# First-quarter gates spread over 24 expert_u tiles instead of 16, with a first part eight tiles shorter

**Profile.** The page is one execution under the profiler, slowest core; times in us unless marked ns, Lnnn a source line. Parts: engine busy times, 40 slices in busy tenths (PEclk is TensorE's granted clock), DMA queues, the critical chain, the costliest instruction groups (busy, mean ns, idle before and its releaser), DMA issues.

```text
span 2782.7 us, 55108 instructions
## 1 busy us (share of the span) xinstructions
PE 2531.5 (91%) x21740; PEld 1998.6 (72%) x21740; DVE 2204.3 (79%) x4401; ACT 876.6 (31%) x1447; POOL 1149.2 (41%) x699
## 2 busy tenths in 40 slices
PE   6987989899987999999889998899988999998898
PEld 4935868489976777777557554699966777775565
DVE  1625252479997999999999795389997999999987
ACT  3322222144411333333223322444302333332233
POOL 3500000067953554566334100459733454564332
PEclk8967979999999999999999999999999999999999
DMA  6333221134566999999679324335677999997786
GB/s 260 124 136 123 101 86 64 62 112 156 175 236 218 360 358 339 359 349 360 236 251 383 136 69 152 106 115 183 211 241 294 354 362 335 352 358 279 249 323 262
DMA packets 177596, 641.96 MB, mean 231 GB/s; under 512 B 20512, under 2 KB 22560, under 8 KB 177184
## 3 DMA queue, kind: packets, MB, share of 16 engines
q1 hardware_dynamic: 103712, 371.41, 38.0%
q0 software_dynamic: 73728, 268.47, 26.4%
HBM read 637.96 MB, written 1.84 MB: 230 GB/s over the span
## 4 chain that ended last, share of the span: by engine, by line
PE 47%; DVE 39%; DMA 6%; issue 3%; ACT 2%; POOL 1%; SPq 1%; ACTq 0%; DVEq 0%
PE banks L1442 12%; PE banks L1512 9%; DVE split L2032 7%; DVE rows L2051 7%; PE banks L1125 5%; DVE picks L2058 5%; DVE hot_i L2003 4%; PE banks L1383 4%; PE banks L1521 4%; PE banks L1197 3%; DVE hot_g L2013 3%; DMA ring<-in_e_v 2%; DVE gated L2025 2%; DVE hot_j L2007 2%; DMA ring<-in_w_tiles 2%
## 5 line engine op out<-in xcount | busy, mean ns | idle before, releaser
L1442 PE MATMUL banks<-h_parts,split 128*128 128x256 f32 (+1 forms) x6144 | 824.7, 293 | 11.1 <-POOL h_parts L738 9.8
L1442 PEld LDWEIGHTS banks<-h_parts,split 128*128 128x128 f32 x6144 | 787.3, 191 | 15.3 <-issue 9.1
L721 POOL TENSOR_TENSOR split<-ring,split 128x1024 fp32r<-128x1024 f32 x128 | 341.4, 2685 | 704.4 <-ACT split L793 703.9
L731 POOL DMA_INDIRECT rows<-in_e_v,row_at x256 | 374.0, 1461 | 396.4 <-DVE picks L2058 364.7
L1512 PE MATMUL banks<-split,coef_parts 128*128 128x512 f32 x1920 | 483.4, 404 | 37.7 <-DVE coef_parts L2042 37.7
L731 POOL DMA_INDIRECT rows<-in_u_rows,row_at x256 | 348.9, 1363 | 402.3 <-DVE dots L2051 382.4
L793 ACT ACTIVATE split<-ring 128x1024 fp32r<-128x1024 f32 x416 | 436.0, 1049 | 80.2 <-DMA ring<-in_e_u 40.5
L1512 PEld LDWEIGHTS banks<-split,coef_parts 128*128 128x128 f32 x1920 | 361.0, 193 | 119.7 <-DVE coef_parts L2042 40.1
L2032 DVE TENSOR_TENSOR split<-ring,split 128x1024 fp32r<-128x1024 f32 x288 | 352.9, 1226 | 29.2 <-ACT split L793 28.6
L1521 PE MATMUL banks<-ring,coef_whole 128*128 128x512 f32 x768 | 348.3, 596 | 11.1 <-DMA ring<-in_e_v 11.0
L2058 DVE SCALAR_TENSOR_TENSOR picks<-rows,row_gate,picks 128x1024 f32<-128x1024 f32 x252 | 317.2, 1276 | 2.2 <-DMA rows<-in_e_v,row_at 2.2
(11 more groups left out here) (281 smaller groups left out, 2802.9 us busy)
## 6 DMA issues: line engine op xcount, KB each, us to landing
ring<-in_e_u SPq DMA_DIRECT2D x256, 512.0 KB, 5.5
ring<-in_e_v SPq DMA_DIRECT2D x256, 512.0 KB, 4.8
ring<-in_w_tiles SPq DMA_DIRECT2D x167, 512.0 KB, 4.4
arena<-in_w_tiles SPq DMA_DIRECT2D x9, 512.0 KB, 16.5
rows<-in_u_rows,row_at POOLq DMA_INDIRECT x256, 7.2
rows<-in_e_v,row_at POOLq DMA_INDIRECT x256, 6.2
smallm<-in_w_tiles SPq DMA_DIRECT2D x4, 512.0 KB, 9.0
x_sb<-in_x_t SPq DMA_DIRECT2D x2, 768.0 KB, 6.7
```

Of the source, the lines that this page charges most:

```text
L721: pool.tensor_tensor(split[:, (2 * p_ + 1) * D:(2 * p_ + 2) * D], ring[:, r * D:(r + 1) * D], split[:, 2 * p_ * D:(2 * p_ + 1) * D].bitcas ...
L731: pool.indirect_dma_start(row_slot(n), None, table, bass.IndirectOffsetOnAxis(ap=row_at[:, s:s + 1], axis=0))\
L1442: mm = pe.matmul(out, part(e, x, c * P, (c + 1) * P), hp4[:, y, c, t0:], start=(c == 0 and x == 0 and y == 0), stop=(c == DC - 1 and x == 1))
```

**Starting point.**

- profiled execution: 2784.59 us, span 2782.7 us
- busy, share of the span: PE 91%, VectorE 79%, GpSimd 41%, ScalarE 31%
- 750 to 782 us (end of the first part, layer 0): PE 30.75, VectorE 29.62, GpSimd 31.39 of 32 us
- 800 to 820 us (16 gate tiles): PE 16.74, VectorE 19.45, GpSimd 7.57 of 20 us
- 876 to 884 us (turn to the `v` tiles): PE 0, VectorE 0 of 8 us; granted clock 0.50
- first gate product, layer 0 and 1: 786.18 and 1998.64 us
- first `v` product, layer 0 and 1: 884.85 and 2096.63 us
- start of one gate's products to start of the tile behind them: 797.59 to 798.00 us

**Task.**

```python
def block(xb):
    q = (xb @ wq).reshape(P, PEER_HEADS, 2, D_HALF)
    s = jnp.einsum('phcd,ckd->phck', q, sk)
    sv, si = lax.top_k(s, PEER_TOPK)                       # per half: 16 of 128 keys
    cand = (sv[:, :, 0, :, None] + sv[:, :, 1, None, :])   # 256 candidates
    fv, fi = lax.top_k(cand, PEER_TOPK)                    # 16 of them
    eidx = jnp.take_along_axis(cidx, fi, axis=-1)
    gate = jax.nn.softmax(fv, axis=-1)
    ue, ve = eu[eidx], ev[eidx]
    act = jax.nn.gelu(jnp.einsum('phkd,pd->phk', ue, xb))
    return jnp.einsum('phk,phkd->pd', gate * act, ve)
```

**Patch.** Eight `u` tiles move from the first part behind it. The 32 gates and 24 context rows that stood beside 16 whole tiles now stand beside 24: eight whole tiles with one gate each, twelve whole ones with two or one, and four split ones of kind D with two or one. GpSimd makes rests for 56 tiles, not 64, and VectorE for four more. The transposes of the routes stay three tiles before the end of the first part, so eight tiles earlier. With `TAIL = 0` the new branches for whole tiles in the first part are never taken.

```diff
--- before.py
+++ after.py
@@ -120,30 +120,33 @@
 
 
 
-U_START = JQ + JQ // 2
+U_START = JQ + JQ // 4
 START = [("q", j) for j in range(16)] + [("u", j) for j in range(U_START)]
 N_START = len(START)
 ROUTED = N_START - 3
+TAIL = 0
 
 
 class Phase:
 
 
 
-    def __init__(self, first, bodies, what, kind, gates, uq, u0, vq, gq, rows):
+    def __init__(self, first, bodies, what, kind, gates, uq, u0, vq, gq, g0, rows):
         self.first, self.bodies, self.what, self.kind, self.gates = first, bodies, what, kind, gates
-        self.uq, self.u0, self.vq, self.gq, self.rows = uq, u0, vq, gq, rows
+        self.uq, self.u0, self.vq, self.gq, self.g0, self.rows = uq, u0, vq, gq, g0, rows
         self.n_u, self.n_v, self.n_g = what.count("u"), what.count("v"), sum(gates)
 
 
 PHASES = (
-    Phase(64, 4, "uuuu", "NNNN", (2, 2, 2, 2), 1, 16, None, 0, (1, 2, 1, 2)),
-    Phase(80, 16, "vuvu", "DDND", (0, 1, 0, 1), 2, 0, 0, 1, (1, 1, 2, 1)),
-    Phase(144, 16, "vuvu", "DDND", (0, 1, 0, 1), 3, 0, 1, 2, (1, 1, 2, 1)),
-    Phase(208, 8, "vvvv", "DDND", (1, 1, 1, 1), None, 0, 2, 3, (1, 1, 1, 1)),
-    Phase(240, 8, "vvvv", "DDND", (0, 0, 0, 0), None, 0, 3, None, (1, 1, 2, 1)),
+    Phase(56, 2, "uuuu", "NNNN", (1, 1, 1, 1), 1, 8, None, 0, 0, (2, 1, 2, 1)),
+    Phase(64, 3, "uuuu", "NNNN", (2, 1, 2, 1), 1, 16, None, 0, 8, (1, 1, 1, 1)),
+    Phase(76, 1, "uuuu", "DDDD", (2, 2, 1, 1), 1, 28, None, 0, 26, (0, 0, 0, 0)),
+    Phase(80, 16, "vuvu", "DDND", (0, 1, 0, 1), 2, 0, 0, 1, 0, (1, 1, 2, 1)),
+    Phase(144, 16, "vuvu", "DDND", (0, 1, 0, 1), 3, 0, 1, 2, 0, (1, 1, 2, 1)),
+    Phase(208, 8, "vvvv", "DDND", (1, 1, 1, 1), None, 0, 2, 3, 0, (1, 1, 1, 1)),
+    Phase(240, 8, "vvvv", "DDND", (0, 0, 0, 0), None, 0, 3, None, 0, (1, 1, 2, 1)),
 )
-KIND = "P" * N_START + "".join(p.kind * p.bodies for p in PHASES)
+KIND = "P" * (N_START - TAIL) + "N" * TAIL + "".join(p.kind * p.bodies for p in PHASES)
 N_U = NK
 N_ROWS = 2 * SLOTS
 FIRST_DOTS = 104
@@ -737,7 +740,7 @@
                     pool.wait_ge(hi_h, DC * l + c + 1)
                     pool.tensor_tensor(hp4[:, 1, c], ph[:, c], hp4[:, 0, c].bitcast(F32), ALU.subtract)\
                         .then_inc(lo_h, 1)
-                for e in range(1, N_START):
+                for e in range(1, N_START - TAIL):
                     rest(e)
                 pool.wait_ge(at_ready, l + 1)
                 for g in range(GRING):
@@ -1027,8 +1030,9 @@
                         dots_gelu(0, 0, FIRST_DOTS)
                     if stage.vq == 2:
                         dots_gelu(1, FIRST_DOTS, SLOTS)
-                    with act.Fori(0, stage.bodies - 1) as it:
-                        body(it, False)
+                    if stage.bodies > 1:
+                        with act.Fori(0, stage.bodies - 1) as it:
+                            body(it, False)
                     body(stage.bodies - 1, True)
 
                 for b in range(2):
@@ -1462,7 +1466,10 @@
                     mm.then_inc(s_mm, 1)
 
                 for e, (kind, j) in enumerate(START):
-                    rest_ready(e, "P")
+                    if KIND[e] == "P":
+                        rest_ready(e, "P")
+                    elif KIND[e - 1] == "P":
+                        pe.wait_ge(h_whole, 2 * l + 2)
                     if e == 0:
                         for c in range(DC - 1):
                             pe.wait_ge(lo_h, DC * l + c + 1)
@@ -1480,7 +1487,11 @@
                         product(e, bank[j % 2][:, 0:T], range(DC)).then_inc(tile_used, 1)
                     else:
                         pe.wait_ge(gelu_done, U0 + j + 1)
-                        product(e, bank[(6, 5)[j % 2]][:, 0:TL], range(DC), T_CTX).then_inc(tile_used, 1)
+                        if KIND[e] == "P":
+                            product(e, bank[(6, 5)[j % 2]][:, 0:TL], range(DC), T_CTX).then_inc(tile_used, 1)
+                        else:
+                            pe.wait_ge(w_land[(N0 + e) % RING], 16 * ((N0 + e) // RING + 1))
+                            whole_product(e, bank[(6, 5)[j % 2]][:, 0:TL]).then_inc(tile_used, 1)
                     if 1 <= e <= 16:
                         score(e - 1)
                     if e == ROUTED:
@@ -1495,7 +1506,7 @@
 
                     def tokens(i, s):
 
-                        g = M0 + stage.gq * JQ + s
+                        g = M0 + stage.gq * JQ + stage.g0 + s
 
                         pe.wait_ge(mult_done, val(i, stage.n_g, g + 1))
                         pe.wait_ge(oh_ready, val(i, 2 * stage.n_g, 2 * (g + 1)))
@@ -2087,7 +2098,7 @@
                             for _ in range(stage.rows[k]):
                                 take_row(row)
                                 row += 1
-                            if i == stage.bodies - 1 and k == 3 and stage.gq is not None:
+                            if i == stage.bodies - 1 and k == 3 and stage.gq is not None and g % JQ == 0:
                                 gate(g - 1)
                             if k in split_v(stage) and i + 1 < stage.bodies:
                                 coef_lo(at, i + 1, k)
```

**Estimate beforehand.** Routing, then TensorE's tiles, then the split tail's series of loads were to set the pace: +13 us a layer, less 2 for landings and clock, so +11, or +22 in two layers: 2805 us, range 2787 to 2824.

**Outcome.** The edit hardly moved the run time (+0.27%).

The changed kernel took 2790.03 us (median of 19 runs, 2782.18 to 2796.61) against 2781.09 us for the kernel before beside it (19 runs, 2774.48 to 2788.51): ratio 1.0027, 95% interval 1.0018 to 1.0036. By the ratio it is some 7.5 us slower (the medians lie 8.9 us apart); 22 us were forecast. The profiled execution has a span of 2789.7 us against 2782.7.

The account below looks back on a forecast made before the run.

Parts of the forecast that it names:

- the wait for the routes: End of the first part: TensorE reaches the route transposes 23 us early and waits for VectorE's routing, instead of 1.25 us.
- the routing get 8 us shorter: VectorE's routing: GpSimd's rests end early, one-hot products shrink, 8 us less 2 for a cold clock; gates begin near 780.
- with the gates spread TensorE sets the pace: Gates over 24 tiles no longer bind VectorE; TensorE takes 3.54 us a tile, 0.41 a gate; tile 72 ends near 849.
- the price of the split tail: Four split tiles after whole ones: from tile 72's end to the first value product 49 us, reaching 898 against 884.85.
- the 13 us a layer: First value product later by 13 us a layer, at 898 against 884.85, before 2 us were taken off.
- the series of loads: Split tail: loads of 76, 77, 78, 79 and 83 each wait for the previous rest; two more links at 9.5 us.
- less time at half clock: TensorE's clock: less time at half clock, together with shorter landings, takes 2 us off the 13 a layer.

**Why the prediction had the direction right and the size wrong.**

The main cause: the change traded one idle time of TensorE for another and made its work dearer. In layer 0, from the start of the expert part (GpSimd's first rest) to the first product with a `v` tile (the first value product), TensorE's 11.8 us of gaps between the gates went, and 12.9 us more stand in front of the first gate, where the one wait for the routes has grown from 1.25 to 14.1 us. The idle time is 32.3 us before and 32.9 after, and TensorE is busy for 300.1 instead of 294.9 us. So the first value product comes 5.8 us later. In layer 1 it comes 7.9 us later: the idle time is 30.7 and 33.8 us, the busy time 294.5 and 299.3. It is the wait for the routes that keeps the change from paying. With the routing cut short by leaving out the one-hot work of the two latent token blocks, that wait went: the changed kernel then took 0.9901 of the time of the kernel before (0.9864 to 0.9938), while the same cut in the kernel before changed nothing (1.0007, 0.9987 to 1.0027).

Right: the wait for the routes. The prediction let eight tiles of 2.9 us (23 us) leave the first part, so that TensorE would wait for VectorE's routing, and it let the routing get 8 us shorter because GpSimd's rests end early, less 2 us for a slower clock behind the wait. All of this came. Three of the last four one-hot operations had taken 3.3 to 3.4 us each before, and all four took 1.2 after; the transposes of the routes came 10.2 us sooner after the start of the expert part in layer 0 (211.9 against 222.1). The transposes and the products behind them took 1.8 us longer after the wait. The first gate came 8.4 and 6.4 us sooner; 6 had been forecast. The page "SBUF — State Buffer" of the Trainium skill, section "Who interferes with whom", says that a VectorE instruction with two inputs in SBUF contends with a GpSimd instruction that reads SBUF, for a port pair that is an exclusive lock, and that a reduction does not contend on trn2. The trace agrees: the operations with two inputs took 3.3 us beside the rests and 1.2 without, the reductions 2.24 us either way.

Right: with the gates spread TensorE sets the pace. The first seventeen whole tiles and their 22 gates took 69.07 us, all of them busy; 69 had been reckoned.

Wrong: the step that failed is the price of the split tail. The change puts four split tiles (a rounded part and a rest, made by other engines before TensorE can start) behind the whole ones. The prediction reckoned that their loads, each held until the rest of a tile before it is made, form a series, and that this series has two more links of 9.5 us than the one at the turn to the value tiles before: 30 + 19 = 49 us from the end of the fourth whole tile from the last to the first value product. It took 43.8 us in layer 0 and 43.3 in layer 1. The series is there, but the two links that came on top measured 7.4 and 7.9 us (7.2 and 7.7 in layer 1), some 15 us and not 19, and its first rest came 7.5 us after the end of that whole tile, where it had been 9.4 at the turn before.

Nor is the growth of that stretch, 13.8 us, lost time of TensorE. Four more split tiles and four more gates are worked off in it: TensorE is busy for 30.5 us of the 43.8 and idle for 13.3, against 14.7 and 15.4 us of the 30.15 before. Yet the work does not set its length, since with the tail's loads put ahead of those that wait for a rest the same work took 30.5 us; the series does, in the changed kernel as in the one before.

Of the 13 us a layer that the prediction expected at the first value product, 5.8 and 7.9 came: 5 to 6 us a layer less by the tail, and 2.4 and 0.4 us less since the gates began sooner than reckoned.

Not shown as the cause of the loss: the series of loads. It is dear, but it was there before. With the loads put in order, so that none stands behind one that waits for a rest, the changed kernel's first value product came 9.7 and 9.3 us earlier, and that of the kernel before 9.3 and 6.5. With order in both the changed kernel is still 5.3 and 5.1 us behind at that point. Whole times leave it open: with order in both the two kernels took 2769.11 and 2768.65 us.

Where the 5.2 us of dearer work come from: four more of the tiles are whole ones, at 3.54 instead of 2.9 us, 2.6 us; and products behind the new waits begin at 1.2 instead of 2.4 GHz. The granted clock was 0.55 from 755 to 765 us, while TensorE waited for the routes, and 0.81 over the 48 products behind that wait; they took 7.17 us, and 5.98 where the wait was gone. Over the 24 products behind a wait of 6.9 us in the tail the clock was 0.50 and they took 5.47 us; a tile later it was 1.00 and they took 3.11. Together with the transposes of the routes (1.54 instead of 0.88 us) these rows give 6.8 us, somewhat more than the 5.2; where the difference went was not traced.

The tail could have been cheaper: with the last four tiles whole instead of split, the loads in their old order, the first value product came 5.2 and 4.6 us sooner, and the kernel was level with the one before (0.9997, 0.9979 to 1.0015). So splitting them was no help, and without it the trade of the waits comes out about even.

What the prediction took off for less time at half clock (with shorter landings, 2 us a layer) is not found behind the first value product either: from the first to the last value product the layers took 662.6 and 662.1 us, against 662.3 and 662.4.

Open: the two profiles put 13.5 us into the two expert parts, the whole times 7.5 (5 to 10 by the interval). An unchanged stretch, the part before the first expert part, differs by up to 14 us between executions, so how much of that gap is chance was not settled. It shows again with the loads in order in both kernels: 10.4 us apart at the first value products of the two layers, 0.5 us apart in their medians.

**What to carry to other kernels.**

Shortening the stretch beside a fixed piece of work pays only down to that work's own end. Before moving tiles away from an engine's long job, look at how long TensorE waits for that job now (1.25 us here in layer 0 and nothing in layer 1, so every tile moved out turned into idle time, less what the job itself gained). When a series of waits is found in the new order, look for the same series in the old one before charging it to the change, compare TensorE's idle time in both, and price its links by how long such loads take there.

**What the runs showed that was not expected.**

Putting two loads behind a third, in the kernel before, brought the first value product 9.3 and 6.5 us forward and the whole to 0.9954 (0.9936 to 0.9972). In the one queue that issues these loads, a load that waits for a rest held up the loads behind it, by up to 8.3 us at a time in the changed kernel's tail. The held load itself also took longer: 6.9 us from issue to landing with another tile's load just ahead of it, under 4 us without.

A small VectorE operation was stretched by GpSimd's rests even more than the large ones. The last scaling of the routes, 384 elements, took 1.91 us beside them and 0.56 us without (3.4 times), the one-hot operations of 2,048 elements 3.33 and 1.18 us (2.8 times).
